# A decoder trunk on eight cores: first weights in smaller pieces, a later mask copy, nine FFN 2 items multiplied unsplit in float32, and weight slots opened sooner

## What was changed

There are five parts.

1. Item 0 is loaded and split in three pieces (256, 256 and 512 columns) instead of two; item 1 stays in two. Before the first keys TensorE multiplies the constant ONES with itself 20 times, in float32, 128 columns each, into a bank that is not read.
2. VectorE's wait for the mask and its copy MASKB move from ahead of the first whole item's split to just before the low halves of the queries.
3. KN goes: the normalised keys overwrite KR, and the copy of later keys into KR waits for the low half of the keys two before.
4. Nine items of FFN 2 (five of gate/up, two in each half of the down projection) are not split. TensorE multiplies them as float32 with the float32 activations (HTF, FTW): two matmuls of 512 columns for such an item, where a split one takes four in float32r.
5. The ring has 18 slots, then 4 more after the first half of the last value columns (LOW_TILES_DONE), then 9 after the second (VALUES_DONE); 31 in all instead of 30.

```diff
+WARM = 20
+PIECES = {0: (0, 256, 512, ITEM), 1: (0, 512, ITEM)}
+WHOLE_GU = ((1, 3), (3, 3), (5, 3), (7, 3), (9, 3))
+WHOLE_DOWN = (3, 7)
...
-RAW_SLOTS, RAW_EXTRA, W_SLOTS, W_EXTRA = 16, 14, 5, 3
+RAW_SLOTS, RAW_EXTRA, W_SLOTS, W_EXTRA = 18, 13, 5, 3
...
-EXTRA_FROM = VALUES_DONE + RAW_SLOTS
+EARLY = tuple(RAW_SLOTS + s for s in (0, 1, 4, 5))
+REST = tuple(s for s in range(RAW_SLOTS, RAW_SLOTS + RAW_EXTRA) if s not in EARLY)
+RAW_SLOT, RAW_BEFORE = ring(range(len(ITEMS)), RAW_SLOTS, [
+    (LOW_TILES_DONE + RAW_SLOTS, EARLY, LOW_TILES_DONE), (VALUES_DONE + RAW_SLOTS + len(EARLY), REST, VALUES_DONE)])
...
             def keys_out(a):
                 act.wait_ge(w_used, USED["k", a])
                 if a >= 2:
-                    act.wait_ge(kn_done, a - 1)
+                    act.wait_ge(kl_done, a - 1)
...
@@ f_hi on ScalarE
+                if layer and u in WHOLE_DOWN:
+                    nc.scalar.activation(FTW[:, WHOLE_DOWN.index(u), :, :], src, ACT.Copy).then_inc(ft_lo, 1)
+                    return
...
@@ VectorE, after the split of the first items
-            dve.wait_ge(mask_loaded, 16)
-            nc.vector.tensor_copy(MASKB[:], MASKF[:].unsqueeze(2).broadcast_to([P, QB, 2])).then_inc(mask_ready, 1)
...
             def keys_normal(a):
                 dve.wait_ge(rk_done, a + 1)
-                if a:
-                    dve.wait_ge(kl_done, a)
-                nc.vector.tensor_tensor(KN[:], KR[a % 2][:], RK[:], ALU.mult).then_inc(kn_done, 1)
+                nc.vector.tensor_tensor(KR[a % 2][:], KR[a % 2][:], RK[:], ALU.mult).then_inc(kn_done, 1)
...
             def queries_lo():
+                dve.wait_ge(mask_loaded, 16)
+                nc.vector.tensor_copy(MASKB[:], MASKF[:].unsqueeze(2).broadcast_to([P, QB, 2])).then_inc(mask_ready, 1)
...
@@ TensorE
+            def whole_product(dst, part, raw, last):
+                return nc.tensor.matmul(dst[0:MAIN, :], part, raw, start=False, stop=last, skip_group_check=True)
...
             def first_keys():
+                pe.wait_ge(eps_ready, 2)
+                for _ in range(WARM):
+                    nc.tensor.matmul(bank(7)[:, 0:P], ONES[:], ONES[:], start=True, stop=True)
...
+                            if whole:
+                                mm = whole_product(GU[g % 3], HTF[:, k, 0:MAIN], raw[:, w], k == KT - 1)
+                                continue
                             mm = tile_product(layer, GU[g % 3], HT[:, k, :], wh[:, w], wl[:, w], k == 0, k == KT - 1)
```

More of the change, by code:

```diff
@@ L126 @@
 PROJ_BANKS = 3
+WARM = 20
+PIECES = {0: (0, 256, 512, ITEM), 1: (0, 512, ITEM)}
+PIECE_COUNT = {(0, 0): 1, (0, 1): 2, (1, 0): 3}
 BANK_OF, BANK_TURN, _uses = {}, {}, []
@@ L139, with ring @@
 A_SLOTS, K_SLOTS, Z_SLOTS = 3, 3, 2
-def ring(items, slots, extra, extra_from, extra_free):
+WHOLE_GU = ((1, 3), (3, 3), (5, 3), (7, 3), (9, 3))
+WHOLE_DOWN = (3, 7)
+WHOLE = {("gu", 1, u, i) for u, i in WHOLE_GU} | {("down", 1, n, i) for n in range(2) for i in WHOLE_DOWN}
+SPLIT = [i for i, name in enumerate(ITEMS) if name not in WHOLE]
+SPLIT_COUNT = [sum(j <= i for j in SPLIT) for i in range(len(ITEMS))]
+def ring(items, slots, extras):
     slot, before, free = {}, {}, [(s, None) for s in range(slots)]
     for i in items:
-        if i == extra_from:
-            free[0:0] = [(slots + s, extra_free) for s in range(extra)]
+        for first, more, done in extras:
+            if i == first:
+                free[0:0] = [(s, done) for s in more]
         slot[i], before[i] = free.pop(0)
@@ L150, in ring @@
     return slot, before
-VALUES_DONE = PLACE["v", 3, 1]
-RAW_SLOTS, RAW_EXTRA, W_SLOTS, W_EXTRA = 16, 14, 5, 3
+LOW_TILES_DONE, VALUES_DONE = PLACE["v", 3, 0], PLACE["v", 3, 1]
+RAW_SLOTS, RAW_EXTRA, W_SLOTS, W_EXTRA = 18, 13, 5, 3
 SQUARES_FROM = RAW_SLOTS - KT * SEQ // ITEM
-EXTRA_FROM = VALUES_DONE + RAW_SLOTS
-RAW_SLOT, RAW_BEFORE = ring(range(len(ITEMS)), RAW_SLOTS, RAW_EXTRA, EXTRA_FROM, VALUES_DONE)
-W_SLOT, W_BEFORE = ring(range(len(ITEMS)), W_SLOTS, W_EXTRA, PLACE["wo", 0, 3] + W_SLOTS + 1, PLACE["wo", 0, 3])
+EARLY = tuple(RAW_SLOTS + s for s in (0, 1, 4, 5))
+REST = tuple(s for s in range(RAW_SLOTS, RAW_SLOTS + RAW_EXTRA) if s not in EARLY)
+RAW_SLOT, RAW_BEFORE = ring(range(len(ITEMS)), RAW_SLOTS, [
+    (LOW_TILES_DONE + RAW_SLOTS, EARLY, LOW_TILES_DONE), (VALUES_DONE + RAW_SLOTS + len(EARLY), REST, VALUES_DONE)])
+W_SLOT, W_BEFORE = ring(SPLIT, W_SLOTS, [
+    (PLACE["wo", 0, 3] + W_SLOTS + 1, tuple(range(W_SLOTS, W_SLOTS + W_EXTRA)), PLACE["wo", 0, 3])])
 RAW_USE = [sum(RAW_SLOT[j] == RAW_SLOT[i] for j in range(i)) for i in range(len(ITEMS))]
@@ L165, in splits_until @@
 def splits_until(i, lag):
-    return [j for j in range(len(ITEMS)) if (-1 if W_BEFORE[j] is None else W_BEFORE[j]) <= i - 1 - lag]
+    return [j for j in SPLIT if (-1 if W_BEFORE[j] is None else W_BEFORE[j]) <= i - 1 - lag]
 def build(nc, xt_in, xq_t_in, xq_in, xown_in, vec_in, rows_in, mask_in, table_in, w_in, out):
@@ L205, in build @@
         MASKB = sb("MASKB", [P, QB, 2], BF16)
-        PAIRONESF = sb("PAIRONESF", [P, P])
         PAIRONES = sb("PAIRONES", [P, P], F32R)
-        TRIF = sb("TRIF", [P, P])
+        with ExitStack() as between:
+            FTW = sb("FTW", [P, len(WHOLE_DOWN), 2, MAIN], where=between)
         NEGTRI = sb("NEGTRI", [P, P], F32R)
         NEGBELOW = sb("NEGBELOW", [P, P], F32R)
-        FOLDF = sb("FOLDF", [P, P])
         FOLD = sb("FOLD", [P, P], F32R)
@@ L218, in build @@
         MQ = sb("MQ", [OWN, HEADS])
-        GROWS = sb("GROWS", [3 * KT, P])
         GAINS = sb("GAINS", [P, 3, KT])
@@ L245, in build @@
             RK = sb("RK", [P, SEQ], where=attn)
-            KN = sb("KN", [P, SEQ], where=attn)
             KH, KL = [], []
@@ L251, in build @@
                         XOT = sb("XOT", [P, KT, OWN], where=start)
+                if s == K_SLOTS - 1:
+                    with ExitStack() as start:
+                        PAIRONESF = sb("PAIRONESF", [P, P], where=start)
+                        TRIF = sb("TRIF", [P, P], where=start)
+                        FOLDF = sb("FOLDF", [P, P], where=start)
+                        GROWS = sb("GROWS", [3 * KT, P], where=start)
                 KH.append(sb(f"KH{s}", [P, SEQ], F32R, attn))
@@ L275, in build @@
             with ExitStack() as whole:
-                RAW += [sb(f"RAW{RAW_SLOTS + 10 + s}", [P, ITEM], where=whole) for s in range(4)]
-            WL += [sb(f"WL{RAW_SLOTS + 10 + s}", [P, ITEM], F32R, later) for s in range(4)]
+                RAW += [sb(f"RAW{RAW_SLOTS + 10 + s}", [P, ITEM], where=whole) for s in range(3)]
+            WL += [sb(f"WL{RAW_SLOTS + 10 + s}", [P, ITEM], F32R, later) for s in range(3)]
             WH += [sb(f"WH{W_SLOTS + s}", [P, ITEM], F32R, later) for s in range(1, W_EXTRA)]
@@ L323, in build @@
         xt_loaded = [sem(f"xt_loaded{k}") for k in range(KT)]
-        half_full = [sem(f"half_full{i}") for i in range(2)]
+        piece_full = [sem(f"piece_full{n}") for n in range(3)]
         raw_full = [sem(f"raw_full{s}") for s in range(RAW_SLOTS + RAW_EXTRA)]
         w_hi, w_lo, w_used = sem("w_hi"), sem("w_lo"), sem("w_used")
-        half_hi, half_lo = sem("half_hi"), sem("half_lo")
+        piece_hi, piece_lo = sem("piece_hi"), sem("piece_lo")
         stored = sem("stored")
@@ L382, in load, with load_piece @@
                 sp.dma_start(RAW[RAW_SLOT[i]][:], w_in[i]).then_inc(raw_full[RAW_SLOT[i]], 16)
-            def load_half(i, half):
-                cols = slice(half * HALF, (half + 1) * HALF)
-                sp.dma_start(RAW[RAW_SLOT[i]][:, cols], w_in[i][:, cols]).then_inc(raw_full[RAW_SLOT[i]] if half else half_full[i], 16)
+            def load_piece(i, n):
+                cols = slice(PIECES[i][n], PIECES[i][n + 1])
+                full = piece_full[PIECE_COUNT[i, n] - 1] if (i, n) in PIECE_COUNT else raw_full[RAW_SLOT[i]]
+                sp.dma_start(RAW[RAW_SLOT[i]][:, cols], w_in[i][:, cols]).then_inc(full, 16)
             def load_x(k):
@@ L392, in _ @@
             load_x(0)
-            load_half(0, 0)
+            load_piece(0, 0)
             load_x(1)
+            load_piece(0, 1)
             load_x(2)
-            load_half(1, 0)
+            load_piece(1, 0)
             load_x(3)
-            load_half(0, 1)
+            load_piece(0, 2)
             load_x(4)
             load_x(5)
-            load_half(1, 1)
+            load_piece(1, 1)
             load_x(6)
@@ L469, in refill, with hi_piece @@
                         hi(j)
-            def hi_half(i, half):
-                cols = slice(half * HALF, (half + 1) * HALF)
-                act.wait_ge(raw_full[RAW_SLOT[i]] if half else half_full[i], 16)
+            def hi_piece(i, n):
+                cols, last = slice(PIECES[i][n], PIECES[i][n + 1]), (i, n) not in PIECE_COUNT
+                act.wait_ge(raw_full[RAW_SLOT[i]] if last else piece_full[PIECE_COUNT[i, n] - 1], 16)
```

(71 more changed lines are left out.)

## What the kernel has to compute

```python
def reference(x, mix_norm, ffn_norm, attn_w_qkv, attn_q_norm, attn_k_norm, attn_w_o,
              pool_w, pool_scale, ffn_w_gu, ffn_w_down):
    for i in range(2):                      # DEPTH = 2, x is (1, 512, 1024) float32
        h = rmsnorm(x, mix_norm[i])
        if i % 2 == 0:                      # 16 heads of 64, strictly causal, q and k normalised
            x = x + stick_breaking_attention(h, attn_w_qkv[0], attn_q_norm[0], attn_k_norm[0], attn_w_o[0])
        else:                               # causal means over 2/4/8/16 tokens, four 256x256 maps
            x = x + multiscale_pool_mixer(h, pool_w[0], pool_scale[0])
        h = rmsnorm(x, ffn_norm[i])
        x = x + swiglu_ffn(h, ffn_w_gu[i], ffn_w_down[i])   # D_FF = 2816
    return x
```

## Baseline

| | |
|---|---|
| median of 3 runs | 373.3 us |
| profiled execution | 372.91 us, span of its slowest core 371.2 us |
| spans of the 8 cores | 368.5 to 371.2 us |
| TensorE (PE) busy | 337.4 us, 91% |
| VectorE (DVE) busy | 290.4 us, 78% |
| ScalarE (ACT) busy | 270.4 us, 73% |
| DMA | 91.07 MB, mean 245 GB/s |

### Profiler output for the unedited kernel

How to read it: one execution, slowest core, us unless ns; L and a number is a source line. 1 busy time by engine, 2 the same in 40 slices (tenths; PEclk the granted TensorE clock), 3 DMA queues, 4 the chain that set the end, 5 groups by cost and what they waited for, 6 DMA issues and landing times.

```text
span 371.2 us, 5029 instructions; the slowest of 8 cores (368.5 to 371.2 us)
## 1 busy us (share of the span) xinstructions
PE 337.4 (91%) x1776; PEld 259.8 (70%) x1776; DVE 290.4 (78%) x391; ACT 270.4 (73%) x407; POOL 5.8 (2%) x19
## 2 busy tenths in 40 slices
PE   1849999999999999997999999999786898889995
PEld 1639978888899989984666666666485566666763
DVE  2618678476876664977999999997668799999994
ACT  4653758484876378576998787787566899999990
POOL 4000000000000000010000000000000000000000
PEclk9987999999999899999999999999966999999999
DMA  6994998613202030579999999999999999999970
GB/s 167 317 305 190 266 318 272 211 57 103 64 23 84 14 114 3 170 227 298 336 345 325 338 308 343 349 343 317 324 338 347 342 320 323 338 348 339 312 265 14
DMA packets 26376, 91.07 MB, mean 245 GB/s; under 512 B 3240, under 2 KB 3344, under 8 KB 26352
## 3 DMA queue, kind: packets, MB, share of 16 engines
q1 hardware_dynamic: 26352, 90.76, 74.9%
HBM read 90.48 MB, written 0.26 MB: 244 GB/s over the span
## 4 chain that ended last, share of the span: by engine, by line
PE 68%; ACT 15%; issue 5%; DMA 4%; DVE 3%; SPq 3%; ACTq 0%; DVEq 0%
PE PS L1067 20%; PE PS L1068 19%; PE PS L1069 19%; ACT WH L462 11%; DMA MASKF<-in_mask 4%; PE PS L1270 3%; PE PS L1271 2%; ACT LOW L668 2%; DVE WL L749 2%; ACT S L678 1%; SPq L389 1%; PE PS L1184 1%; PE PS L1182 1%; ACT FTT L685 1%; SPq L382 1%
## 5 line engine op out<-in xcount | busy, mean ns | idle before, releaser
L749 DVE TENSOR_TENSOR WL<-RAW,WH 128x1024 fp32r<-128x1024 f32 x164 | 191.9, 1216 | 13.0 <-ACT WH L462 12.7
L462 ACT ACTIVATE WH<-RAW 128x1024 fp32r<-128x1024 f32 x164 | 162.8, 1050 | 1.7 <-PE PS L1069 0.9
L1067 PE MATMUL PS<-WH,HH 128*128 128x256 f32 x128 | 38.0, 297 | 5.4 <-DVE WL L749 5.4
L1067 PE MATMUL PS<-WH,HT 128*80 128x512 f32 x104 | 41.3, 397 | 0.9 <-DVE WL L749 0.8
L1068 PE MATMUL PS<-WL,HT 128*80 128x512 f32 x104 | 41.0, 395 | 0.0
L1069 PE MATMUL PS<-WH,HT 128*80 128x512 f32 x104 | 40.9, 393 | 0.0
L1270 PE MATMUL PS<-WH,HT 128*128 128x512 f32 x88 | 37.3, 423 | 0.0
L1068 PE MATMUL PS<-WL,HH 128*128 128x256 f32 x128 | 36.9, 289 | 0.0
L1069 PE MATMUL PS<-WH,HL 128*128 128x256 f32 x128 | 36.9, 288 | 0.0
L1271 PE MATMUL PS<-WL,HT 128*128 128x512 f32 x88 | 36.0, 409 | 0.0
L1067 PE MATMUL PS<-HH,WH 128*128 128x512 f32 x64 | 27.6, 431 | 8.5 <-DVE WL L767 7.5
(11 more groups left out here) (172 smaller groups left out, 596.6 us busy)
## 6 DMA issues: line engine op xcount, KB each, us to landing
RAW<-in_weights SPq DMA_DIRECT2D x164, 512.0 KB, 18.5
XT<-in_x_t SPq DMA_DIRECT2D x8, 256.0 KB, 7.7
RAW<-in_weights SPq DMA_DIRECT2D x4, 256.0 KB, 7.2
XOT<-in_x_q_t SPq DMA_DIRECT2D x1, 320.0 KB, 10.2
XQ<-in_x_q SPq DMA_DIRECT2D x1, 320.0 KB, 14.0
X<-in_x_own SPq DMA_DIRECT2D x1, 320.0 KB, 10.3
SCALE<-in_rows SPq DMA_DIRECT2D x1, 256.0 KB, 19.2
out_y<-X SPq DMA_DIRECT2D x2, 128.0 KB, 2.3
```

Source lines behind the costliest of these rows:

```text
L462: nc.scalar.activation(WH[W_SLOT[i]][:], RAW[RAW_SLOT[i]][:], ACT.Copy).then_inc(w_hi, 1)
L749: nc.vector.tensor_tensor(WL[RAW_SLOT[i]][:], RAW[RAW_SLOT[i]][:], WH[W_SLOT[i]][:].bitcast(F32), ALU.subtract).then_inc(w_lo, 1)
L1067: nc.tensor.matmul(out_, lh, rh, start=start, stop=False, skip_group_check=check)
```

## A guess before measuring

Two stretches were to decide: the start, where VectorE waits for the mask, and FFN 2, where VectorE and ScalarE are full. Savings of 5.4 + 0.5 + 7 = 12.9 us gave 360.5 us, range 355.5 to 365.5 us.

## Measured

New time over old: 0.992, so faster.

The changed kernel takes 370.32 us (median), the kernel before 373.11 us beside it; the ratio is 0.992, with a 95% interval of 0.9899 to 0.9941. I had forecast 360.5 us. So the change is faster, but by 2.8 us where 12.9 us were expected. The medians count every run, also two slow ones of the six of the changed kernel (387 and 389 us) and one of the six before (403 us); the ratio is of the other runs, whose medians are 369.9 and 372.9 us.

What follows compares the result with a forecast made beforehand.

Steps and rivals of the forecast that it cites:

- the items save 7 us in FFN 2: FFN 2: unsplit float32 items relieve full VectorE and ScalarE, saving 7 us over gate/up and down parts together.
- The float32 items in gate/up: Gate/up part of FFN 2, VectorE and ScalarE full: each of five unsplit items saves 1 us.
- The float32 items in the down projection: Down part of FFN 2: TensorE becomes the limit, and four unsplit items save about 0.5 us each.
- The start: Before attention: squares' sums start about 5.4 us sooner without the mask's wait, plus 0.5 us from earlier first keys.
- the 5.4 us counted for the mask: Start: VectorE splits item 2 at about 19 us, not after the mask at 26.54; 5.4 us carried through attention.
- Warm-up and pieces: Start: first keys come 1 to 2 us sooner, nearly all hidden by the squares' chain; 0.5 us counted.
- The slots: Ring: loads six items ahead before the full stretch, about 9 us; transfers neither take the gain nor add one.
- The way to no gain that the forecast named: Held keys stall attention 1 us for each of six tiles, FFN 2 gains nothing: about 373 us; within 2% given 0.08.

## Afterwards

### Why the prediction was wrong

**What decided the outcome.** As far as the runs show, the whole gain comes from the mask: VectorE no longer waits for it ahead of the first values. Moving that wait and its copy, and nothing else, took the kernel from 373.54 to 369.07 us. The nine float32 items of FFN 2, the other half of the forecast, bring nothing in sum: with all of them split again the kernel took 369.39 us, with them 370.32 us. Their five in gate/up save 2.3 to 2.7 us, their four in the down projection cost 2.6 us; with those four alone split again the kernel took 366.77 us. The step that failed is that the items save 7 us in FFN 2: it counted what VectorE is relieved of, though TensorE had little room for the work that it takes over.

**The float32 items in gate/up: sized at 5 us, measured 2.3 to 2.7 us.** The forecast took what VectorE and ScalarE are relieved of, 1 us per item, and noted that TensorE pays 1 us, but it never added that to TensorE's own load. Gate/up goes in units of four items, and one item in each second unit is float32. In the timeline of the kernel before (start us, length us), TensorE's fold comes once per unit and waits for ScalarE's copy:

```profile
316.75 0.40 PE L1271 MATMUL PS<-WL,HT 128*128 128x512 f32 x1
317.68 0.50 PE L1245 MATMUL PS<-LOW,FOLD 128*128 128x512 f32 x1 [0.54 <-ACT LOW L668]
...
328.09 0.50 PE L1245 MATMUL PS<-LOW,FOLD 128*128 128x512 f32 x1 [0.54 <-ACT LOW L668]
```

Two units take 10.41 us there. The fold starts 0.93 us after the matmul before it, in the changed kernel 0.26 us after it, so TensorE gives away 0.67 us per unit and needs 9.07 of the 10.41 us. In the changed kernel two units lie between the starts of these two float32 items:

```profile
310.42 1.93 PE L1111 MATMUL PS<-RAW,HTF 128*64 128x512 f32 x4
312.28 0.33 PE L1304 MATMUL PS<-IDENT,F 64*128 64x64 f32 x2
...
313.34 0.40 PE L1313 MATMUL PS<-WL,HT 128*128 128x512 f32 x1
313.60 0.50 PE L1287 MATMUL PS<-LOW,FOLD 128*128 128x512 f32 x1
...
320.44 1.93 PE L1111 MATMUL PS<-RAW,HTF 128*64 128x512 f32 x4
```

The item takes 1.86 us from its start to the next matmul's (four records for two matmuls), where a split one takes 4 x 0.23 = 0.93 us, so it adds 0.93 us. That makes 9.07 + 0.93 = 10.0 us of work for TensorE, and 10.02 us were measured: TensorE itself becomes the limit, without a wait, and of the 1 us per item 0.4 us is left. Five items make 2 us, and some more comes in the first units. The busy time of the window before gives less room than there was, 17.82 of 20 us or 9.28 of 10.41 us, since it counts a matmul that is followed by a wait for 0.40 us, and not for the 0.23 us after which the next one can start. One item in eight was enough to fill the room.

**The float32 items in the down projection: forecast to save 2 us, measured to cost 2.5 us.** The step that failed is "in the down part TensorE becomes the limit, and four items save about 0.5 us each". TensorE is the limit, but there was nothing to save: it had only some 1.8 us of waits that the items could fill. Splits made ahead carried TensorE through the part until 359.3 us, although VectorE takes 1.22 us for an item and TensorE 0.93 us. Only at the last six items did TensorE wait for VectorE, some 0.2 us each; this is the line of those waits, of TensorE's weight loads for VectorE's splits, before the change and from 340 us on (us in total, times, longest):

```profile
PEld PS L1270 <- DVE WL L749: 2.3, 6, 0.4
```

The other 0.5 us were at the fold of the first half. The price was about right. A float32 item in the down projection of the changed kernel:

```profile
353.46 0.40 PE L1313 MATMUL PS<-WL,FTT 128*128 128x512 f32 x1
353.79 1.93 PE L1111 MATMUL PS<-RAW,FTW 128*64 128x512 f32 x4
355.65 0.50 PE L1312 MATMUL PS<-WH,FTT 128*128 128x512 f32 x1
355.99 0.39 PE L1313 MATMUL PS<-WL,FTT 128*128 128x512 f32 x1
```

Split matmuls follow each other at 0.23 us. By that step the item's time runs from 353.46 + 0.23 to 355.99 - 0.23, so 2.07 us, where a split item takes 0.93 us: 1.14 us more, some 0.2 us of it in the steps just before and just behind the item. Three of the four items cost that, and the first, which stands behind transposes, 0.93 us. Together they are 4.4 us of TensorE, of which some 1.8 us went into waits that TensorE had had before, and 2.6 us to the end. The Trainium skill, page "FP8 and Floating Point Precision", section "TensorE Precision Notes", says that a true float32 matmul makes four passes through the array. The trace agrees: one float32 matmul of 512 columns, half of the 1.86 us from 353.79 to 355.65, takes about as long as four float32r matmuls at 0.23 us.

**The start: forecast 5.9 us, measured 3.4 us on the mean of the cores by the first normalised keys** (51.7 us before, 48.3 us after), 4.8 us with the mask's copy alone. The direction was right, the size was not: the 5.4 us counted for the mask took the whole idle time of TensorE as gone. Between 16 and 50 us TensorE waited for 4.7 us on the mean of the cores before the change, and still for 2.4 us after it (1.6 us with the mask's copy alone). What is left stands behind the first values, ahead of the statistics. There TensorE waits for the sums of the squares of x, which VectorE starts once ScalarE has squared the last tile of x, and on four of the eight cores for one more small transfer, GROWS, which landed up to 0.9 us after the sums were done. The timeline of the changed kernel:

```profile
20.41 3.70 ACT L544 ACTIVATE XSQ<-XT 128x2048 f32<-128x2048 f32 x2
...
24.14 4.28 DVE L838 TENSOR_TENSOR XSQ<-XSQ 128x2048 f32<-128x2048 f32 x3 [2.38 <-ACT XSQ L544]
...
28.65 0.27 PE L1155 MATMUL PS<-IDENT,GROWS 24*128 24x24 f32 x1 [2.48 <-DMA GROWS<-in_rows]
28.85 1.87 PE L1157 MATMUL PS<-ONES,XSQ 128*128 128x2 f32 x8
```

On this core, the slowest, the sums began at 24.14 us instead of 27.77 us, 3.6 us sooner and not 5.4. On the mean of the cores they began 4.3 us sooner, and 5.1 us sooner with the mask's copy alone; ScalarE began to square at 19.4 us in the changed kernel and at 18.6 us there.

The granted clock makes the cores differ. Before the change it fell on all of them: from 26 to 36 us it was 0.66 to 0.83. After it, two cores kept 1.00 in this stretch, three had 0.83 and three 0.66. Core 4, the slowest, before and after (length; busy us of TensorE, its weight loads, VectorE, ScalarE and GpSimd; granted clock, DMA share, GB/s):

```profile
26.00:36.00 10.00, 8.09 (x43) 7.45 (x44) 8.47 (x9) 2.59 (x4) 0.00 (x0) 0.66 0.65 250
```

```profile
26.00:36.00 10.00, 7.52 (x32) 6.30 (x31) 8.40 (x12) 5.96 (x12) 0.00 (x0) 0.66 1.02 362
```

The window from 16 to 36 us of the changed kernel, first of core 4, then of core 2:

```profile
16.00:36.00 20.00, 17.45 (x84) 14.87 (x85) 14.30 (x18) 14.46 (x24) 0.00 (x0) 0.83 1.00 332
```

```profile
16.00:36.00 20.00, 17.36 (x112) 15.00 (x111) 14.63 (x18) 15.35 (x25) 0.00 (x0) 1.00 1.00 334
```

With the clock up throughout, core 2 issued 112 matmuls against 84 and had its first normalised keys at 46.3 us, 23.1 us after its sums began; core 4, on which matmuls ran at 1.2 GHz from about 29 to 35 us, at 50.5 us, 26.4 us after. The metric is the slowest core, so the gain that counts is that of a core whose clock fell. How much of the start's gain is luck of one execution stays open: with the same start, but all items split, the first normalised keys came at 47.1 us instead of 48.3, and FFN 2 began at 278.0 us instead of 278.7. The Trainium skill, page "TensorE: Matmul & The Clock Gate", section "What's actually happening", says that the array is throttled by default and that activity releases it. The trace of core 4 agrees: the clock fell behind an idle time of 2.48 us, and was full again from about 35 us, after steady work.

**Warm-up and pieces: forecast to bring the first keys forward by 1 to 2 us, with 0.5 us counted.** The keys were taken out no sooner, at 23.1 us on the mean of the cores against 22.5 us before. The warm-up did give the first real matmuls the full clock, at 0.23 us each instead of 0.43, but TensorE only reached the end of its data sooner and waited for x, whose last tile VectorE was through with at 18.7 us instead of 18.0. And ScalarE takes the keys out directly behind its squares of x, so keys that are ready sooner gain nothing, much as the forecast had said. Two cores of the eight were back at half the clock before the keys were done; on core 4 it was so behind a wait of 2.21 us:

```profile
7.62 0.39 PE L1096 MATMUL PS<-HL,WH 128*128 128x512 f32 x1
7.85 0.40 PE L1097 MATMUL PS<-HH,WL 128*128 128x512 f32 x1
...
11.16 0.47 PE L1095 MATMUL PS<-HH,WH 128*128 128x512 f32 x1 [2.21 <-DVE HL L801]
...
12.28 0.63 PE L1095 MATMUL PS<-HH,WH 128*128 128x512 f32 x1
12.71 0.63 PE L1096 MATMUL PS<-HL,WH 128*128 128x512 f32 x1
```

Without warm-up and third piece, all else as changed, the kernel took 369.06 us.

**The slots: right.** Transfers were forecast to end about 9 us sooner, on top of the earlier start, and to bring nothing by themselves. With the new ring and all items split they ended about ten microseconds sooner than with the old ring and the mask's copy alone, whose start is as early, and the times are the same, 369.39 and 369.07 us.

**The way to no gain that the forecast named** had two halves. That holding the keys longer stalls the attention did not happen: from the first normalised keys to the start of FFN 2 it was 230.5 us before the change and 230.4 us after it. That the float32 items cost TensorE so much that FFN 2 gains nothing is what happened.

**The sum.** 5.9 + 5 + 2 = 12.9 us were forecast; the eight cores' means give 3.5 + 2.3 - 2.5 = 3.3 us, and the medians 2.8 us. Even the slow end of the range, 365.5 us, lies 7.6 us under the 373.1 us of before, more than the whole start was to give: it too assumed that FFN 2 gains.

### What to carry to other kernels

When work is taken off a full engine by giving another engine more, add the new work to the other engine's own need of that stretch first: here 9.07 + 0.93 us against a period of 10.41 us said, from the timeline before and the price of an item, that 0.4 us of each 1 us was to be had. And ask part by part: the same trade gained up to 2.7 us where VectorE was full and TensorE had 1.3 us of waits in two units, and lost 2.6 us in the stretch behind it, where TensorE had 1.8 us of waits and got 4.4 us of work. A small copy that waits for a late transfer belongs behind all work in its queue that doesn't need it; that alone was worth 4.5 us.

### What the runs showed of the hardware

- A float32 matmul of 512 columns takes about 0.93 us at full clock, four times a float32r one (0.23 us). The steps just before and behind a float32 item among split ones are 0.1 us longer each (353.46 to 353.79 us and 355.65 to 355.99 us, so 0.33 and 0.34 us instead of 0.23). Whether the change of type makes them is not shown: the same steps stand around split items for which TensorE waited.
- Idle time of TensorE that is moved, not removed, can cost the clock again in its new place. In the changed kernel it was 1.8 to 2.9 us per core between 16 and 50 us; the granted clock from 16 to 36 us was 1.00 on one core, 0.91 on four and 0.83 on three. From the start of the squares' sums to the first normalised keys it was 23.1 us on the core with 1.00 and 26.3 to 27.0 us on those with 0.83.
- One chip granted less in the densest stretch. With the old ring and the down projection split, TensorE was busy 99.05 of 100 us of FFN 1 at a mean granted clock of 0.90, and FFN 1 took 104.6 us on the mean of the cores; on the other chip, the kernel with the down projection split and the new ring took 98.0 us for it at 1.00. The kernel before took 383.54 us on the one chip and 373.54 us on the other. The window of that run:

```profile
170.00:270.00 100.00, 99.05 (x415) 63.74 (x415) 87.40 (x94) 77.02 (x99) 0.00 (x0) 0.90 1.00 333
```
